# Rows of the moving operand that all begin at the same place in a 256-byte line, in an eight-core gated-conv and ConvFFN block

**Profiler page.** How to read it: one execution, slowest core, us unless ns; L and a number is a source line. 1 busy time by engine, 2 the same in 40 slices (tenths; PEclk the granted TensorE clock), 3 DMA queues, 4 the chain that set the end, 5 groups by cost and what they waited for, 6 DMA issues and landing times.

```text
span 319.0 us, 7024 instructions; the slowest of 8 cores (318.1 to 319.0 us)
## 1 busy us (share of the span) xinstructions
PE 302.7 (95%) x2440; PEld 294.5 (92%) x2440; DVE 242.5 (76%) x410; ACT 166.8 (52%) x296; POOL 3.9 (1%) x10
## 2 busy tenths in 40 slices
PE   6877679999999999999999999999999999999996
PEld 3867678899999999999999999999999999999995
DVE  0689993899999999999699999977787764545510
ACT  3455545454445587687486766556464563333300
POOL 1200000000000000100000000000000000000000
PEclk9999999999999999999999999999999999999999
DMA  6999999999999999987749999897795668755100
GB/s 175 310 322 333 354 335 300 327 334 330 338 335 313 333 332 340 340 277 185 212 139 273 240 254 273 255 251 233 215 261 178 217 195 220 226 172 133 36 18 17
DMA packets 22645, 79.20 MB, mean 248 GB/s; under 512 B 2513, under 2 KB 3665, under 8 KB 22610
## 3 DMA queue, kind: packets, MB, share of 16 engines
q1 hardware_dynamic: 22610, 78.75, 79.7%
HBM read 77.69 MB, written 1.05 MB: 247 GB/s over the span
## 4 chain that ended last, share of the span: by engine, by line
PE 68%; DMA 11%; DVE 9%; issue 6%; ACT 4%; DVEq 0%; SPq 0%; ACTq 0%
PE ps L867 21%; PE ps L871 20%; PE ps L870 20%; PE ps L879 6%; DMA ada<-ada_t 5%; DVE ada L601 3%; DMA raw<-weights 3%; DMA x<-x_t 2%; DVE w_lo L663 2%; ACT w_hi L419 2%; DVE h_lo L656 1%; DVE x L695 1%; DVE h L646 1%; ACT shift L444 1%; DVE mid_lo L701 1%
## 5 line engine op out<-in xcount | busy, mean ns | idle before, releaser
L867 PE MATMUL ps<-h_hi,w_hi 128*128 128x258 f32 (+2 forms) x448 | 127.3, 284 | 9.2 <-DVE h_lo L637 8.0
L870 PE MATMUL ps<-h_lo,w_hi 128*128 128x258 f32 (+2 forms) x448 | 125.8, 281 | 0.0
L871 PE MATMUL ps<-h_hi,w_lo 128*128 128x258 f32 (+2 forms) x448 | 125.6, 280 | 0.0
L663 DVE TENSOR_TENSOR w_lo<-raw,w_hi 128x1024 fp32r<-128x1024 f32 x92 | 111.1, 1218 | 2.5 <-ACT w_hi L419 2.2
L419 ACT ACTIVATE w_hi<-raw 128x1024 fp32r<-128x1024 f32 x92 | 96.3, 1051 | 31.8 <-PE ps L867 27.4
L867 PEld LDWEIGHTS ps<-h_hi,w_hi 128*128 128x128 f32 x448 | 84.2, 188 | 11.4 <-issue 11.3
L871 PEld LDWEIGHTS ps<-h_hi,w_lo 128*128 128x128 f32 x448 | 84.5, 189 | 0.0
L870 PEld LDWEIGHTS ps<-h_lo,w_hi 128*128 128x128 f32 x448 | 84.1, 188 | 0.1
L867 PE MATMUL ps<-mid_hi,w_hi 128*128 128x256 f32 (+2 forms) x288 | 81.0, 281 | 0.4 <-DVE mid_lo L707 0.4
L871 PE MATMUL ps<-mid_hi,w_lo 128*128 128x256 f32 (+2 forms) x288 | 80.2, 278 | 0.0
L870 PE MATMUL ps<-mid_lo,w_hi 128*128 128x256 f32 (+2 forms) x288 | 80.2, 278 | 0.0
(11 more groups left out here) (82 smaller groups left out, 207.4 us busy)
## 6 DMA issues: line engine op xcount, KB each, us to landing
raw<-weights SPq DMA_DIRECT2D x98, 512.0 KB, 6.8
ada<-ada_t SPq DMA_DIRECT2D x48, 512.0 KB, 13.8
x<-x_t SPq DMA_DIRECT2D x2, 520.0 KB, 5.6
out_t<-work SPq DMA_DIRECT2D x8, 128.0 KB, 3.5
cols_sb<-cols SPq DMA_DIRECT2D x1, 77.5 KB, 9.3
work<-c_row SPq DMA_DIRECT2D x1, 4.0 KB
```

Of the source, the lines that this page charges most:

```text
L663: dve.tensor_tensor(w_lo[:, n % SPLIT, :], raw[:, n % RAW, :], w_hi[:, n % SPLIT, :].bitcast(F32), ALU.subtract).then_inc(w_lo_made, 1)
L867: first = pe.matmul(out_cols, hi, v_hi, start=start, stop=False)
L870: pe.matmul(out_cols, hi, v_lo, start=False, stop=False)
L871: op = pe.matmul(out_cols, lo, v_hi, start=False, stop=stop)
```

**Old kernel.**

| | before |
|---|---|
| time, median of 3 (lowest to highest) | 322.72 us (321.66 to 324.98) |
| span of the profiled execution (slowest core) | 319.0 us |
| spans of the 8 cores | 318.1 to 319.0 us |
| TensorE matmul busy | 302.7 us (95%), 2440 instructions |
| VectorE busy | 242.5 us (76%) |
| ScalarE busy | 166.8 us (52%) |
| granted TensorE clock, all cores | 0.999 to 1.000 |
| DMA | 79.20 MB, mean 248 GB/s |
| chain of waits that ended last | PE 68%, DMA 11%, DVE 9%, issue 6%, ACT 4% |

**Task.**

```python
def short_conv_mixer(h, w_in, w_conv, w_out):
    b_gate, c_gate, xh = jnp.split(h @ w_in, 3, axis=-1)
    return (b_gate * causal_dwconv(c_gate * xh, w_conv)) @ w_out      # 3 taps

def conv_ffn(h, w_up, w_conv, w_down):
    u, g = jnp.split(h @ w_up, 2, axis=-1)
    return (jax.nn.silu(causal_dwconv(u, w_conv)) * g) @ w_down       # 3 taps

def reference(x, c, ...):                    # x (1, 2048, 1024) fp32, depth 1
    mod = silu(c) @ ada_w + ada_b
    sh1, sc1, gt1, sh2, sc2, gt2 = jnp.split(mod, 6, axis=-1)
    h = rmsnorm(x, ln_mix_g) * (1.0 + sc1) + sh1
    x = x + gt1 * short_conv_mixer(h, ...)
    h = rmsnorm(x, ln_ffn_g) * (1.0 + sc2) + sh2
    return x + gt2 * conv_ffn(h, ...)
```

**Patch.** The rows of h, y and v now lie at the start of their 320 floats, so that every read of them begins at 64 modulo 256 bytes, whether it has 256, 258 or 260 columns. For that the b outputs read the 260 columns of c and x, the g outputs the 258 columns of u, and their consumers take the columns they need from PSUM with an offset; the second h is written from column 0 instead of column 2. The rows of mid (256 columns, 256 apart) stay as they are.

```diff
-H_ROW = 2 * HALO - (2 * HALO) % LINE + LINE + OWN
-H_AT = H_ROW - N1
+H_ROW = LINE + OWN
...
-        h_hi, h_lo = h_hi_rows[:, :, H_AT:H_ROW], h_lo_rows[:, :, H_AT:H_ROW]
-        y_hi = mid_hi[:].rearrange("p f n -> p (f n)")[:, 0:NK * H_ROW].rearrange("p (k n) -> p k n", n=H_ROW)[:, :, H_ROW - N2:]
+        h_hi, h_lo = h_hi_rows[:, :, 0:N1], h_lo_rows[:, :, 0:N1]
+        y_hi = mid_hi[:].rearrange("p f n -> p (f n)")[:, 0:NK * H_ROW].rearrange("p (k n) -> p k n", n=H_ROW)[:, :, 0:N2]
...
-        v_hi = mid_hi[:].rearrange("p f n -> p (f n)")[:, v_cols].rearrange("p (k n) -> p k n", n=H_ROW)[:, :, V_AT:H_ROW]
+        v_hi = mid_hi[:].rearrange("p f n -> p (f n)")[:, v_cols].rearrange("p (k n) -> p k n", n=H_ROW)[:, :, 0:V_N]
...
-                act.activation(h_hi[:, k, HALO:2 * HALO], h[:, k % H_RING, 0:HALO], ACT.Identity, bias=halo_shift[:, k:k + 1])
-                act.activation(h_hi[:, k, 2 * HALO:N1], h[:, k % H_RING, HALO:N2], ACT.Identity, bias=shift[:, 1, k:k + 1]
+                act.activation(h_hi[:, k, 0:HALO], h[:, k % H_RING, 0:HALO], ACT.Identity, bias=halo_shift[:, k:k + 1])
+                act.activation(h_hi[:, k, HALO:N2], h[:, k % H_RING, HALO:N2], ACT.Identity, bias=shift[:, 1, k:k + 1]
...
-                dve.tensor_tensor(y(k), ps[:, (3 * k + 2) % BANKS, 0:N2], y(k), ALU.mult).then_inc(y_made, 1)
+                dve.tensor_tensor(y(k), ps[:, (3 * k + 2) % BANKS, HALO:N1], y(k), ALU.mult).then_inc(y_made, 1)
...
-                dve.tensor_tensor(z(f), ps[:, (2 * f + 1) % BANKS, 0:OWN], z(f), ALU.mult).then_inc(gated, 1)
+                dve.tensor_tensor(z(f), ps[:, (2 * f + 1) % BANKS, HALO:N2], z(f), ALU.mult).then_inc(gated, 1)
...
             def in_product(n, o, k, tile):
 
-                cut = slice(HALO, N1) if o % 3 == 2 else slice(0, N1)
-                product(n, tile, ps[:, o % BANKS, 0:cut.stop - cut.start], h_hi[:, k, cut], h_lo[:, k, cut], k == 0, k == NK - 1,
-                        tile == 0)
+                product(n, tile, ps[:, o % BANKS, 0:N1], h_hi[:, k, :], h_lo[:, k, :], k == 0, k == NK - 1, tile == 0)
...
             def up_product(n, o, k, tile):
 
-                cut = slice(2 * HALO, N1) if o % 2 == 1 else slice(HALO, N1)
-                product(n, tile, ps[:, o % BANKS, 0:cut.stop - cut.start], h_hi[:, k, cut], h_lo[:, k, cut], k == 0, k == NK - 1,
-                        tile == 0)
+                product(n, tile, ps[:, o % BANKS, 0:N2], h_hi[:, k, 0:N2], h_lo[:, k, 0:N2], k == 0, k == NK - 1, tile == 0)
```

More of the change, by code:

```diff
@@ L228, in build_program @@
         PAIR = 2 * N1
-        h_hi, h_lo = h_hi_rows[:, :, H_AT:H_ROW], h_lo_rows[:, :, H_AT:H_ROW]
-        y_hi = mid_hi[:].rearrange("p f n -> p (f n)")[:, 0:NK * H_ROW].rearrange("p (k n) -> p k n", n=H_ROW)[:, :, H_ROW - N2:]
-        y_lo = mid_lo[:].rearrange("p f n -> p (f n)")[:, 0:NK * H_ROW].rearrange("p (k n) -> p k n", n=H_ROW)[:, :, H_ROW - N2:]
+        h_hi, h_lo = h_hi_rows[:, :, 0:N1], h_lo_rows[:, :, 0:N1]
+        y_hi = mid_hi[:].rearrange("p f n -> p (f n)")[:, 0:NK * H_ROW].rearrange("p (k n) -> p k n", n=H_ROW)[:, :, 0:N2]
+        y_lo = mid_lo[:].rearrange("p f n -> p (f n)")[:, 0:NK * H_ROW].rearrange("p (k n) -> p k n", n=H_ROW)[:, :, 0:N2]
         V_SHIFTS = 2
         V_N = V_SHIFTS + N2
-        V_AT = H_ROW - V_N
         v_cols = slice(NK * H_ROW, 2 * NK * H_ROW)
-        v_hi = mid_hi[:].rearrange("p f n -> p (f n)")[:, v_cols].rearrange("p (k n) -> p k n", n=H_ROW)[:, :, V_AT:H_ROW]
-        v_lo = mid_lo[:].rearrange("p f n -> p (f n)")[:, v_cols].rearrange("p (k n) -> p k n", n=H_ROW)[:, :, V_AT:H_ROW]
+        v_hi = mid_hi[:].rearrange("p f n -> p (f n)")[:, v_cols].rearrange("p (k n) -> p k n", n=H_ROW)[:, :, 0:V_N]
+        v_lo = mid_lo[:].rearrange("p f n -> p (f n)")[:, v_cols].rearrange("p (k n) -> p k n", n=H_ROW)[:, :, 0:V_N]
         c_row = work[0:1, NK // 2 * PAIR:NK // 2 * PAIR + D]
@@ L654, in make_h_lo @@
                 for cut, by in ((slice(0, HALO), halo_shift[:, k:k + 1]), (slice(HALO, N2), shift[:, 1, k:k + 1])):
-                    to = slice(cut.start + HALO, cut.stop + HALO)
-                    op = dve.scalar_tensor_tensor(out=h_lo[:, k, to], in0=h[:, k % H_RING, cut], scalar=by,
-                                                  in1=h_hi[:, k, to].bitcast(F32), op0=ALU.add, op1=ALU.subtract)
+                    op = dve.scalar_tensor_tensor(out=h_lo[:, k, cut], in0=h[:, k % H_RING, cut], scalar=by,
+                                                  in1=h_hi[:, k, cut].bitcast(F32), op0=ALU.add, op1=ALU.subtract)
                 op.then_inc(h_ready, 1)
@@ L876, in raw_product @@
             def raw_product(n, o, k, tile):
-                cut = slice(HALO, N1) if o % 3 == 2 else slice(0, N1)
-                return pe.matmul(ps[:, o % BANKS, 0:cut.stop - cut.start], raw[:, n % RAW, tile * P:(tile + 1) * P],
-                                 h_in(k)[:, cut], start=k == 0, stop=k == NK - 1)
+                return pe.matmul(ps[:, o % BANKS, 0:N1], raw[:, n % RAW, tile * P:(tile + 1) * P], h_in(k),
+                                 start=k == 0, stop=k == NK - 1)
             def first_product(k, o):
@@ L952, in _ @@
                         continue
-                    cut = slice(HALO, N1) if o % 3 == 2 else slice(0, N1)
-                    op = product(k, o, ps[:, o, 0:cut.stop - cut.start], h_hi[:, k, cut], h_lo[:, k, cut], k == 0, False, False)
+                    op = product(k, o, ps[:, o, 0:N1], h_hi[:, k, :], h_lo[:, k, :], k == 0, False, False)
                     if o == TILES - 1:
```

**Outcome.** Slower: a run takes 0.78% more time than it did.

| | before | after |
|---|---|---|
| time, median (lowest to highest), 12 runs each | 322.69 us (321.55 to 325.18) | 325.37 us (324.89 to 327.27) |
| ratio after / before, 95% interval | | 1.0078 [1.0051, 1.0105] |
| span of the profiled execution, slowest core | 319.0 us | 323.4 us |
| spans of the 8 cores | 318.1 to 319.0 us | 321.2 to 323.4 us |
| TensorE matmul busy | 302.7 us | 305.2 us |

The kernel is slower by 0.8%. The h part of the up projection runs from the first h_hi product behind the v outputs to the first mid product: on the core with the longest span that is 148.19 to 255.96 us before (107.8 us) and 149.41 to 260.45 us after (111.0 us). The other engines have the same busy time.

A forecast was written before the change was run, and what follows sets the result against it. It took TensorE to bound the kernel where the change acts. Added g columns cost 3.0 us, added b columns and moved starts nothing: 322.7 + 3.0 = 325.7 us; it predicted 325.5 us, between 319.0 and 327.5.

The forecast's parts named there:

- TensorE bounds the up projection: Up projection: TensorE busy 60.00 of 60 us at full clock, DMA not full (0.89), so wider matmul spacing lengthens the run.
- distances between starts are to be read instead of the printed lengths: TensorE matmuls: the cost is the distance between starts, 113.3 or 120.0 ns, not the printed 276 to 290 ns, which overlap.
- The term for g: g outputs, up projection: 256 to 258 columns costs 6.7 ns on each of 456 matmuls, 3.0 us, all on the path.
- the two columns added to the b outputs are free: b outputs: going from 258 to 260 columns costs nothing, as both stand 120.0 ns apart.
- aligned starts bring nothing: Rows of moved operands: from an aligned start 256 columns still touch 16 pieces, 258 and 260 still 17, so no gain.
- the price goes in steps of 16 columns, 64 bytes: Matmul rows: 256 columns touch 16 pieces of 64 bytes, 258 and 260 touch 17; one step costs 6.7 ns.
- The rival: Remaining 258- and 260-column products: only ragged first pieces cost 16 columns; about 5.8 ns less each, 319 us; faster by over 1%: 0.19.

The follow-up runs named there:

- the kernel with many starts: Full change, but 19 g outputs each read 256 columns from their own start; only 64 modulo 256 reached 113.3 ns, others 116.1 to 122.2; no time given.

**Why the prediction came out right, and which of its steps were wrong.**

The forecast was 325.5 us (319.0 to 327.5). Its sum, 3.0 us on 322.7, gave 325.7; no term stands for the 0.2 us between them. Measured were 325.37 us, a ratio of 1.0078 [1.0051, 1.0105] to before.

The main cause: the g outputs of the up projection read 258 columns in place of 256, and their 456 matmuls, all on TensorE's path, stand 120.0 to 120.8 ns apart in place of 113.3. The h part of the up projection, from its first product that reads h to the first that reads mid, grew from 107.81 to 110.85 us (mean of eight cores), 3.04 us. With g alone put back to 256 columns from the same start it took 107.67 to 107.78 us; with the columns added and no row moved it took 110.3 us. The time of the kernel with g put back was 1.0023 [0.9970, 1.0076] of before; its executions fall into two groups some 3 us apart, as do those of the kernel before, so the stage is the stronger evidence.

- That TensorE bounds the up projection, and that distances between starts are to be read instead of the printed lengths: held. The stretch from 165 to 225 us is fully busy before and after, with 514 and 499 matmuls. The printed length of a g product rose from 276 to 284 ns, 8 ns, close to the 7.5 ns by which the distance rose on the same core.
- The term for g, 456 x 6.7 ns = 3.0 us: the sum held, with 3.04 us in the stage, and partly by luck, as two errors cancelled. With the columns added and no row moved the stage grew by 2.5 us only: the first three matmuls of a 256-column output had stood about 119 ns apart before as well, behind the 258-column ones, so not all 456 had the low price to lose. The rest came from the new starts, which the sum had at nothing: on six cores the products of 258 columns went on to 120.8 ns from 64, 0.6 to 0.7 us in the stage, and on two they stayed at 120.0.
- That the two columns added to the b outputs are free: held as far as the runs tell. 258 columns from 56 and 260 from 48 or 64 all stand 120.0 ns apart, and with all but g left changed the time was 1.0023 [0.9970, 1.0076] of before.
- That aligned starts bring nothing: no gain came, but it was not neutral. 258 columns cost 120.8 ns from 64 on most cores and 120.0 from 56. The starts moved with no column added, so that g read its 256 columns from 72, lengthened the stage by 2.5 to 2.9 us. (The time of that kernel, 1.0111 [1.0050, 1.0172] of before, also holds a slower down projection on three cores.)
- The step that failed is the reason given for the 6.7 ns, "the price goes in steps of 16 columns, 64 bytes", with 16 pieces touched before and 17 after. It fitted the three forms that the trace of before has, and no more. 256 columns that fill 16 pieces exactly stood at 113.3 ns from 64, but at 119.4 from 128, 117.8 from 192 and 118.9 from 0. 272 columns touch the same 17 pieces as 258 and cost 2.5 ns more. With no moving row touched, weights 64 bytes later took 256-column products from 113.3 to 118.8 ns.
- The rival, that only a ragged first piece costs a whole one, would have brought 258 columns from 64 to 114.2 ns. They stood at 120.0 to 120.8; it is out.

What holds in the place of the steps: of the widths and starts tried, 256 columns at 64 modulo 256, with weights at 128 modulo 256, are the good case (113.3 ns, 6.6 over the 106.7 of the columns, where a core reaches it), and nearly every other pays 9 to 16 ns over its columns. The kernel before had its g and down products there; the change took g out of it. With the weights moved by 64 bytes, and with the rows of h moved by 64 bytes instead, the same 118.8 ns came out, in the same sequence from matmul to matmul: where moving rows and weight tiles lie against each other has a part in it. Why, in the memory, was not shown: a conflict of the moving reads with the weight loads that run beside them would fit, but no run takes the loads away. Open too is what decides whether the good case takes its price: at the same addresses a core can hold 117.8 ns through a whole down projection whose neighbours hold 113.3, and one core changed from the one to the other inside a stage.

The Trainium skill, TensorE: Matmul & The Clock Gate, section "Wait — 56ns, not 53.3ns?", gives the width at 2.4 GHz plus about 2.5 ns for matmuls back to back. Worked out by it, as an estimate, 256 columns would stand at 109.2 ns and 258 at 110.0, and the change would cost 0.4 us; the traces have 113.3 and 120.0 to 120.8 ns, and the measurement decides.

The time rose by 2.7 us between medians and the up part by 3.0. The spans of the profiled executions differ by more, 318.8 to 322.6 us between the medians of the cores: 3.0 of it is the up part, 0.2 the y products of 258 columns (192 x 0.8 ns), and the rest lies ahead of the up projection, where the cores differ from one another by as much.

**What to carry to other kernels.**

Read the cost of a matmul form from the distance between starts, for each width and start of its rows, and do not make a law of three forms: a rule that fits them can be wrong at the next width. Here two more columns, or 64 bytes more ahead of the weights, cost 5 to 7 ns on each matmul that had the low price, so before columns are added "for alignment" on a TensorE-bound stage, find which form has the lowest distance over its columns and keep the most frequent product in it. An array allocated earlier or later is a change to the inner loop if it moves weights against moving rows modulo 256 bytes. Where times fall into two groups, compare the stage, core by core, before a difference is put down to the change.

**What the runs showed of the hardware.**

- Where the weights lie against the moving rows changes the distance between matmuls. With the weight buffers 64 bytes later and all moving rows where they were, 256-column products went from 113.3 to 118.8 ns in the up projection and 118.7 in the down projection. The Trainium skill, SBUF — State Buffer, section "Who interferes with whom", has two independent read ports for TensorE, one for the moving operand and one for the weight load. By this measurement the distance still depends on how the two lie to each other; that the ports disturb one another is not shown.
- The same code at the same addresses has two prices. With only the columns added six of eight cores ran the whole down projection at 117.8 ns, two at 113.3; with only the starts moved it was three of eight, with 272 columns in the up outputs all eight. The clock was 1.00 in all of them, and at a steady clock a core kept its price for all of the stage, 2.3 us of difference. It is not the core's own, though. In the kernel with many starts one core stood at 117.8 ns in the down projection, its granted clock fell to 0.81 and came back, and it went on at 113.3. The two timeline pairs are at full clock, 27 matmuls in 3.18 us and 24 in 2.72; the window lies between them:

```profile
284.47 0.28 PE L868 MATMUL ps<-mid_hi,w_hi 128*128 128x256 f32 x1
...
287.65 0.28 PE L868 MATMUL ps<-mid_hi,w_hi 128*128 128x256 f32 x1
...
294.60:299.20 4.60, 4.60 (x37) 4.60 (x36) 2.51 (x3) 1.11 (x2) 0.00 (x0) 0.81 0.51 167
...
300.54 0.28 PE L868 MATMUL ps<-mid_hi,w_hi 128*128 128x256 f32 x1
...
303.26 0.28 PE L868 MATMUL ps<-mid_hi,w_hi 128*128 128x256 f32 x1
```

- The second price may be behind a spread of the times. Of the 12 executions of the kernel before eight took 321.55 to 323.09 us and four 324.66 to 325.18. Measured again 19 times beside the experiments, it took 324.09 to 324.98 in five, and each of these had a core with a span of 322.5 to 323.4 us where most had about 319. As an estimate, 117.8 in place of 113.3 ns on the 456 g and 528 down matmuls would be 4.4 us; no trace of such an execution was kept.
- 258 columns from 64 modulo 256 stood 120.8 ns apart on six cores and 120.0 on two in one execution.
